# Mixture-of-experts stage: first choice of rows from the router's counts, row-tiled combine, last sums in other banks

### Which function is being tuned?

```python
def hierarchical_moe(h, w_grp, b_grp, w_exp, b_exp, w_gate_up, w_down):
    xt = h.reshape(N, D)
    grp_prob = jax.nn.softmax((xt @ w_grp).astype(jnp.float32) + b_grp, axis=-1)
    grp_w, grp_idx = lax.top_k(grp_prob, 1)
    exp_logits = ((xt @ w_exp).astype(jnp.float32) + b_exp).reshape(N, N_GROUPS, EXPERTS_PER_GROUP)
    exp_logits = jnp.take_along_axis(exp_logits, grp_idx[:, :, None], axis=1)[:, 0]
    top_w, top_idx = lax.top_k(jax.nn.softmax(exp_logits, axis=-1), TOP_K)
    top_w = top_w / jnp.sum(top_w, axis=-1, keepdims=True)
    weights = grp_w * top_w
    expert_id = grp_idx * EXPERTS_PER_GROUP + top_idx
    combine = jnp.zeros((N, N_EXPERTS), jnp.float32).at[jnp.arange(N)[:, None], expert_id].add(weights)
    ...
        gu = jnp.einsum('nd,edf->nef', xt, w_gate_up[sl])
        gate, up = jnp.split(gu, 2, axis=-1)
        act = jax.nn.silu(gate) * up * combine[:, sl, None].astype(gu.dtype)
        y = y + jnp.einsum('nef,efd->nd', act, w_down[sl])
```

### Which lines change?

1. The router. The counts come from three matmuls in fp32r on joined columns instead of five in float32. The small DVE steps are reordered, some waits between independent ones go, the scale of the norm is computed ahead of the copy of the logits, and the copy of the counts ahead of the softmax weights. Item 0 belongs to expert 0, so its `oh` is made from the counts of column 0 (`first_e`) and not from `tab`; `turned_rows(0)` moves from behind the whole table to behind `item`.
2. Down and combine. The four partition groups of the down product now hold the four chunks of columns, and the four parts of the contraction are accumulated in one bank; one copy by ScalarE takes all to `yt` instead of four. The combine then has four matmuls for each tile of tokens that contract over 32 partitions each, into four banks. `down_done` comes once an item. The second tile of tokens of an item is combined behind the first gate-and-up block of the next item.
3. The end. The second tile of the last item goes to banks that are free then (`last_sums`); the output is stored as one block for the first tile and four for the second.

```diff
...
     def __call__(self, ins):
+        self.go(ins)
+        self.eng.wait_ge(self.sem, self.n)
+
+    def go(self, ins):
+
         self.n += 1
         ins.then_inc(self.sem, 1)
-        self.eng.wait_ge(self.sem, self.n)
...
     xg = at("xg", [P, 512], MC)
-    yt = at("yt", [P, 2, 512], MC + 2 * K)
+    yt = at("yt", [P, 512], MC + 2 * K)
     xt = at("xt", [P, 4, P], MC + 6 * K)
...
     wc = at("wc", [P, 2, TT], MC + 13 * K + 512)
+    before_r = at("before_r", [P, P], MC + 14 * K, F32R)
+    ones_r = at("ones_r", [P, P], MC + 14 * K + 512, F32R)
...
         "nsa_act": [("nsa_sd", 1), ("nsa_gates", 1), ("cmp_s", 1), ("cmp_sd", 1), ("cmp_exp", 1)],
-        "router_dve": [("r_hi", 16), ("r_lt", 1), ("r_shift", 1), ("r_onehot", 1), ("overflow_known", 1)],
+        "router_dve": [("r_hi", 16), ("r_lt", 1), ("r_onehot", 1), ("r_shift", 1), ("overflow_known", 1)],
         "router_pe": [("r_turned", 8), ("r_logit", 1), ("r_lturned", 1), ("r_rank", 1)],
...
     ek = rb("ek", [P, TT, 2, NE])
-    e12 = rb("e12", [P, TT, NE])
+    e12 = rb("e12", [P, TT, NE], F32R)
+    first_e = rb("first_e", [P, TT, 1])
     rank = rb("rank", [P, 3, NE])
...
     gfp = rb("gfp", [P, KT])
+    sums = [pj[1][:, 0:512], pj[1][:, 512:1024], px[2][:], px[3][:]]
+    last_sums = [pj[0][:, 0:512], pj[0][:, 512:1024], px[0][:], px[1][:]]
     ahead = [at("ahead0", [P, 4096], HR_AT), at("ahead1", [P, 4096], rb_off[0])]
...
                 else:
-                    sp.wait_ge(S("down_done"), n * 4)
+                    sp.wait_ge(S("down_done"), n)
                 expert_slot(e, s_)
...
         ov = out[0].rearrange("(a p) d -> p a d", p=P)
+
+        sp.wait_ge(S("summed"), (nov + NE) * 8)
+        sp.dma_start(ov[:, 0, :], x_sb[:, 0, :]).then_inc(S("out_done"), 16)
         for c in range(4):
-            sp.wait_ge(S("summed"), (nov + NE) * 8 + (2 * c - 4))
-            sp.dma_start(ov[:, :, c * 512:(c + 1) * 512], x_sb[:, :, c * 512:(c + 1) * 512]).then_inc(S("out_done"), 16)
-        sp.wait_ge(S("out_done"), 64)
+            sp.wait_ge(S("summed"), (nov + NE) * 8 + c + 1)
+            sp.dma_start(ov[:, 1, c * 512:(c + 1) * 512], x_sb[:, 1, c * 512:(c + 1) * 512]).then_inc(S("out_done"), 16)
+        sp.wait_ge(S("out_done"), 80)
         sp.wait_ge(S("gates_out0"), 16 * 6)
...
             act.activation(sgm[:], px[1][:, 256:512].rearrange("p (h c) -> p h c", h=2)[:, :, 0:64], ACT.Sigmoid).then_inc(S("sig_done"), 1)
-            for c in range(4):
-                act.wait_ge(S("down_done"), n * 4 + (c + 1))
-                act.activation(yt[:, c % 2, :], pj[1][:, c % 2 * 512:(c % 2 + 1) * 512], ACT.Copy).then_inc(S("y_ready"), 1)
+            act.wait_ge(S("down_done"), n + 1)
+            act.activation(yt[:], pj[0][:, 0:512], ACT.Copy).then_inc(S("y_ready"), 1)
...
         pe.wait_ge(S("r_onehot"), V("r_onehot") + 1)
-        pe.matmul(px[0][:, 0:NE], C("before"), e12[:, 0, :], start=True, stop=True)
-        pe.matmul(px[0][:, NE:2 * NE], C("ones"), e12[:, 0, :], start=True, stop=False)
-        pe.matmul(px[0][:, NE:2 * NE], C("before"), e12[:, 1, :], start=False, stop=True)
-        pe.matmul(px[0][:, 2 * NE:3 * NE], C("ones"), e12[:, 0, :], start=True, stop=False)
-        pe.matmul(px[0][:, 2 * NE:3 * NE], C("ones"), e12[:, 1, :], start=False, stop=True).then_inc(S("r_rank"), 1)
+        e01 = e12[:].rearrange("p a e -> p (a e)")
+        pe.matmul(px[2][:, 0:2 * NE], before_r[:], e01, start=True, stop=False, skip_group_check=True)
+        pe.matmul(px[2][:, NE:3 * NE].rearrange("p (a e) -> p a e", a=2), ones_r[:], over(e12[:, 0, :], 1, [P, 2, NE]),
+                  start=False, stop=False, skip_group_check=True)
+        pe.matmul(px[2][:, 2 * NE:3 * NE], ones_r[:], e12[:, 1, :], start=False, stop=True, skip_group_check=True).then_inc(S("r_rank"), 1)
...
             pe.wait_ge(S("n2_x"), 2)
+            if type(n) is not int or n > 1:
+                pe.wait_ge(S("y_ready"), n - 1)
             pe.wait_ge(S("oh_ready"), n + 1)
...
-        def combine(n, c):
-
-            pe.wait_ge(S("y_ready"), n * 4 + (c + 1))
-            for tt in range(TT):
-                pe.wait_ge(S("summed"), n * 8 + (2 * c + tt + 1))
-                pe.matmul(px[2 + tt][:], ohwt[:, tt * P:(tt + 1) * P], yt[:, c % 2, :], start=True, stop=True).then_inc(S("combined"), 1)
+        def combine(n, tt):
+
+            for c in range(4):
+                pe.wait_ge(S("summed"), n * 8 + (4 * tt + c + 1))
+                mm = pe.matmul(sums[c], ohwt[c * 32:(c + 1) * 32, tt * P:(tt + 1) * P], yt[c * 32:(c + 1) * 32, :], start=True, stop=True)
+            mm.then_inc(S("combined"), 1)
...
                     mm.then_inc(S(f"used{s_}"), 1)
+
+                if s_ == 0 and peeled != 0:
+                    combine(n - 1, 1)
             choose_rows(n + 1)
...
             pe.wait_ge(S("act_ready"), n + 1)
-
+            for f in range(4):
+                g, h = f // 2, f % 2
+                if h == 0:
+                    pe.wait_ge(S(f"expert{4 + g}"), (n + 1) * 16)
+                for c in range(4):
+                    mm = pe.matmul(pj[0][c * 32:(c + 1) * 32, 0:512], act_t[:, h, g * 32:(g + 1) * 32],
+                                   RING[:, 4 + g, h * 2048 + c * 512:h * 2048 + (c + 1) * 512], start=f == 0, stop=f == 3)
+            mm.then_inc(S("down_done"), 1)
             pe.wait_ge(S("ohwt_ready"), n + 1)
-            for c in range(4):
-                for f in range(4):
-                    g, h = f // 2, f % 2
-                    if c == 0 and h == 0:
-                        pe.wait_ge(S(f"expert{4 + g}"), (n + 1) * 16)
-                    mm = pe.matmul(pj[1][f * 32:(f + 1) * 32, c % 2 * 512:(c % 2 + 1) * 512], act_t[:, h, g * 32:(g + 1) * 32],
-                                   RING[:, 4 + g, h * 2048 + c * 512:h * 2048 + (c + 1) * 512], start=True, stop=True)
-                mm.then_inc(S("down_done"), 1)
-                if c:
-                    combine(n, c - 1)
-            combine(n, 3)
+            pe.wait_ge(S("y_ready"), n + 1)
+            combine(n, 0)
         choose_rows(0)
...
         item_pe(1, 1)
-        item_loop(pe, item_pe, 2)
+        nov = item_loop(pe, item_pe, 2)
+        pe.wait_ge(S("xt_ready"), nov + (NE + 1))
+        for c in range(4):
+            mm = pe.matmul(last_sums[c], ohwt[c * 32:(c + 1) * 32, P:2 * P], yt[c * 32:(c + 1) * 32, :], start=True, stop=True)
+        mm.then_inc(S("combined"), 1)
...
-        link(dve.tensor_copy(gl8[:], over(C("padmax"), 1, [P, TT, 8])))
+        def mark_rows(n):
+
+            dve.tensor_tensor(oh[:], over(C("slot4")[:, 0:SLOTS], 1, [P, TT, SLOTS]),
+                              tab[:, 0, :, bass.ds(n, 1)].to_broadcast([P, TT, SLOTS]), ALU.is_equal).then_inc(S("oh_ready"), 1)
+
+        def turned_rows(n):
+
+            dve.wait_ge(S("x_turned"), n + 1)
+            dve.tensor_tensor(xt[:].rearrange("p j (q s) -> p j q s", q=4), px[0][:].rearrange("p (j q s) -> p j q s", j=4, q=4),
+                              gfp[:].rearrange("p (q j) -> p j q", q=4).unsqueeze(3).to_broadcast([P, 4, 4, 32]), ALU.mult).then_inc(S("xt_ready"), 1)
+
+        link.go(dve.tensor_copy(gl8[:], over(C("padmax"), 1, [P, TT, 8])))
+        link.go(dve.tensor_copy(before_r[:], C("before")))
+        link(dve.tensor_copy(ones_r[:], C("ones")))
         r_gain_dve(dve, 3)
-        dve.wait_ge(S("r_logit"), V("r_logit") + 1)
-        dve.tensor_copy(ltb[0:NROUTE, :], px[3][0:NROUTE, 0:T]).then_inc(S("r_lt"), 1)
         dve.wait_ge(S("n2_sq"), 8)
...
         rstd_dve(dve, link, "n2")
+        dve.wait_ge(S("r_logit"), V("r_logit") + 1)
+        dve.tensor_copy(ltb[0:NROUTE, :], px[3][0:NROUTE, 0:T]).then_inc(S("r_lt"), 1)
         dve.wait_ge(S("r_lturned"), V("r_lturned") + 1)
         dve.wait_ge(S("router_in"), 80)
-        for tt in range(TT):
-            link(dve.scalar_tensor_tensor(lg[:, tt, :], px[0][:, tt * 64:tt * 64 + NROUTE], stat[:, 8 + tt:9 + tt], brt[:], ALU.mult, ALU.add))
+        link.go(dve.scalar_tensor_tensor(lg[:, 0, :], px[0][:, 0:NROUTE], stat[:, 8:9], brt[:], ALU.mult, ALU.add))
+        link(dve.scalar_tensor_tensor(lg[:, 1, :], px[0][:, 64:64 + NROUTE], stat[:, 9:10], brt[:], ALU.mult, ALU.add))
         link(dve.tensor_copy(gl8[:, :, 0:NG], lg[:, :, 0:NG]))
-        for tt in range(TT):
-            link(dve.max(mx8[:, tt, 0, :], gl8[:, tt, :]))
-            link(dve.max_index(ix8[:, tt, 0, :], mx8[:, tt, 0, :], gl8[:, tt, :]))
+        link.go(dve.max(mx8[:, 0, 0, :], gl8[:, 0, :]))
+        link(dve.max(mx8[:, 1, 0, :], gl8[:, 1, :]))
+        link.go(dve.max_index(ix8[:, 0, 0, :], mx8[:, 0, 0, :], gl8[:, 0, :]))
+        link(dve.max_index(ix8[:, 1, 0, :], mx8[:, 1, 0, :], gl8[:, 1, :]))
         link(dve.tensor_copy(ixf[:, :, 0:1], ix8[:, :, 0, 0:1]))
-        link(dve.tensor_tensor(ohg[:], over(C("iota32")[:, 0:NG], 1, [P, TT, NG]), ixf[:, :, 0:1].to_broadcast([P, TT, NG]), ALU.is_equal))
```

(67 more changed lines are left out.)

### What does the profiler show before the change?

How to read it: one execution, slowest core, us unless ns; L and a number is a source line. 1 busy time by engine, 2 the same in 40 slices (tenths; PEclk the granted TensorE clock), 3 DMA queues, 4 the chain that set the end, 5 groups by cost and what they waited for, 6 DMA issues and landing times.

```text
span 1743.3 us, 27301 instructions
## 1 busy us (share of the span) xinstructions
PE 1563.6 (90%) x10756; PEld 938.1 (54%) x10756; DVE 616.9 (35%) x1088; ACT 575.8 (33%) x945; POOL 620.9 (36%) x482
## 2 busy tenths in 40 slices
PE   6999999999999999994988888988888989898988
PEld 5998888888877878872333232323232323232322
DVE  2461333446666625014332222222232223232323
ACT  5552454454454456433221211121212121212111
POOL 4895887687888889960000000000000000000000
PEclk9999999999999999996999898989898989898989
DMA  7853454444454488954999999999999999999996
GB/s 273 234 207 132 168 183 170 157 169 145 154 196 169 135 274 327 335 188 172 401 429 427 429 429 429 428 427 430 429 428 427 430 429 428 427 430 429 428 428 279
DMA packets 110871, 549.59 MB, mean 315 GB/s; under 512 B 19620, under 2 KB 21976, under 8 KB 85592
## 3 DMA queue, kind: packets, MB, share of 16 engines
q1 hardware_dynamic: 110552, 548.69, 79.4%
q10 hardware_dynamic: 256, 0.03, 0.0%
HBM read 540.28 MB, written 8.39 MB: 315 GB/s over the span
## 4 chain that ended last, share of the span: by engine, by line
PE 56%; DMA 32%; DVE 5%; ACT 2%; issue 2%; SPq 1%; POOL 1%; ACTq 0%; DVEq 0%
DMA ring<-in_w_down 31%; PE pj L463 24%; PE pj L1684 10%; PE px L1644 8%; PE pj L470 7%; PE px L1166 1%; PE px L1661 1%; SPq L1453 1%; POOL wr L427 1%; DVE zb L1132 1%; DMA ring<-in_w_in 1%; PE px L959 1%; DVE st L1180 1%; DVE wbuf L1101 1%; PE px L889 1%
## 5 line engine op out<-in xcount | busy, mean ns | idle before, releaser
L427 POOL TENSOR_TENSOR wr<-ring,wr 128x512 fp32r<-128x512 f32 (+1 forms) x472 | 617.1, 1336 | 152.6 <-ACT wr L422 147.5
L463 PE MATMUL pj<-wr,hr 128*128 128x512 f32 x1920 | 453.3, 393 | 2.7 <-ACT wr L422 1.4
L463 PEld LDWEIGHTS pj<-wr,hr 128*128 128x128 f32 x1920 | 355.7, 188 | 80.5 <-issue 5.0
L422 ACT ACTIVATE wr<-ring 128x512 fp32r<-128x512 f32 (+1 forms) x480 | 285.4, 616 | 253.4 <-PE pj L463 160.7
L1684 PE MATMUL pj<-ring,act_t 128*32 128x512 f32 x1024 | 213.3, 766 | 104.3 <-DVE ohwt L1826 49.0
L1832 DVE TENSOR_TENSOR x_sb<-x_sb,px 128x512 f32<-128x512 f32 x256 | 176.1, 688 | 337.0 <-PE px L1644 337.0
L1644 PE MATMUL px<-yt,ohwt 128*128 128x512 f32 x512 | 261.9, 640 | 0.0
L1661 PE MATMUL px<-ring,xt 128*32 128x256 f32 x4032 | 242.6, 392 | 13.4 <-DMA ring<-in_w_gate_up 12.3
L1661 PEld LDWEIGHTS px<-ring,xt 128*32 128x32 f32 x4032 | 128.6, 109 | 134.8 <-DMA ring<-in_w_gate_up 25.5
L1579 ACT ACTIVATE yt<-pj 128x512 f32<-128x512 f32 x128 | 76.4, 597 | 362.8 <-PE pj L1684 362.8
L1644 PEld LDWEIGHTS px<-yt,ohwt 128*128 128x128 f32 x512 | 89.4, 200 | 195.1 <-issue 102.8
(11 more groups left out here) (326 smaller groups left out, 882.9 us busy)
## 6 DMA issues: line engine op xcount, KB each, us to landing
ring<-in_w_gate_up SPq DMA_DIRECT2D x126, 2048.0 KB, 21.9
ring<-in_w_down SPq DMA_DIRECT2D x64, 2048.0 KB, 15.2
ring<-in_w_in SPq DMA_DIRECT2D x44, 2048.0 KB, 8.0
ring<-in_w_out SPq DMA_DIRECT2D x8, 2048.0 KB, 10.6
ring<-in_w_branch SPq DMA_DIRECT2D x8, 1024.0 KB, 6.4
gsb<-gates_d SPq DMA_DIRECT2D x12, 512.0 KB, 7.0
ring<-in_w_branch SPq DMA_DIRECT2D x8, 512.0 KB, 6.7
ahead<-in_w_gate_up SPq DMA_DIRECT2D x2, 2048.0 KB, 7.9
```

What stands on the lines that cost most here:

```text
L422: act.activation(half(hi), src, ACT.Copy).then_inc(S("split_hi"), 1)
L427: e.tensor_tensor(half(lo), src, half(hi).bitcast(F32), ALU.subtract).then_inc(S(done), 1)
L463: mm = pe.matmul(bank[:, tt * 512:(tt + 1) * 512], a_(ah, tt), wu[wh], start=first and n == 0, stop=last and n == 2)
```

### What were the times without the change?

| | |
|---|---|
| time, median of 3 runs | 1742.28 us (1742.11 to 1743.79) |
| profiled execution, its own time | 1745.15 us |
| span of the profile | 1743.3 us |
| PE busy | 1563.6 us (90%) |
| PE weight load busy | 938.1 us (54%) |
| DVE busy | 616.9 us (35%) |
| ACT busy | 575.8 us (33%) |
| POOL busy | 620.9 us (36%) |
| bytes moved by DMA | 549.59 MB, 315 GB/s over the span |
| chain that ended last | PE 56%, DMA 32%, DVE 5%, ACT 2% |
| the largest parts of the chain by line | DMA ring<-in_w_down 31%, PE L463 24%, PE L1684 10%, PE L1644 8% |

### What was predicted before the run?

The prediction took the weight stream to bound the expert stage, so time could come only from where it stands still: 11.7 + 2 + 3.5 = 17.2 us off 1742.3 gives 1725.1 us, predicted as 1725, range 1720 to 1732.

### Faster or slower?

Faster: a run takes 0.96% less time than it did.

The changed kernel took 1729.03 us (median of 7 runs, 1726.59 to 1734.19), beside 1744.02 us for the kernel before in the same series (7 runs, 1742.11 to 1750.65). The ratio is 0.9904, 95% interval 0.9883 to 0.9925: 0.75 to 1.17% faster. The two medians lie 15.0 us apart, and the ratio makes it 16.7 us of 1744. The profiled execution took 1727.01 us, its span is 1725.1 us, 18.2 us under that of before.

The account below looks back on a forecast made before the run.

Parts of the forecast that it names:

- Work saved inside an expert buys nothing: Expert stage from the second item on: weights bound it at 427 to 430 GB/s, so PE, ACT and DVE savings gain nothing.
- Head: Router to first expert: xt moves from 813.65 to about 802 us, so the weight stream restarts 11.7 us earlier.
- the scale of the norm: Router: it comes some 2 us earlier, and with it h2, the softmax weights and item.
- a copy of the counts: Router: it leaves the chain to the first expert's input, 0.4 us.
- The standstill in the stream around the second expert: Window 850:870, DMA share 0.89: the stop, read as down blocks freed late, goes; 2 us gained.
- Tail: Last down product to last sum falls from 13.9 to 11.6 us; with a half as large last store, 3.5 us gained.
- the half of the down product behind the last landing: Tail: counted as two cold rounds of down, 3.4 us.
- the sums: Tail: eight sums of 0.75 us each, 6.0 us.
- The last store: End of the kernel: half as large, counted within the tail's 3.5 us.
- The feared case: Expert stage: row-tiled matmuls don't overlap, second tile's combine delays blocks; 31 items take 1 us more each, 1756 us; slower 0.03.

### Why was the prediction right, and where one of its terms was off?

The main cause first: the expert stage is bound by the stream of weights, and the kernel became faster by the time that this stream stands still. It now restarts 11.4 us earlier behind the router, it loses its standstill around the second expert (2.8 us), and the end behind it is 2.0 us shorter. Together 16.3 us; the rest of the 18.2 us between the two profiled spans arose in the mixing stage, which the change doesn't touch. By all runs the ratio is 0.9904 (0.9883 to 0.9925), about 17 us of 1744. The forecast time, 1725.1 us, lies 3.9 us under the median of 1729.03; 1.7 of these come from its base, 1742.28 us of three runs, where the seven of the same series have 1744.02.

- **Work saved inside an expert buys nothing: right.** PE's busy time in 800 us of the stage fell from 690 to 535 us and the rate stayed at 428 to 429 GB/s; with the down product made twice PE was 605 us busy, and the stream took 904.8 us as against 904.7. By the Trainium skill, "Perfetto Trace Analysis", section Roofline, a single core that is active alone is bounded by its 16 DMA engines at about 435 GB/s. The traces agree, with 427 to 430 GB/s in every full slice of the stage.
- **Head, 11.7 us forecast: right.** The start of the first expert's input moved from 31.57 to 19.90 us behind the mixing stage, 11.67 us, and the first reload of a block by 11.41. With this first choice made from the table again and everything else kept, that input came at 29.04 us and the kernel took 8.6 us more; so 9.1 us of the head are the way past the table. The other 2.5 are the scale of the norm, forecast at some 2 us and measured at 2.1, and a copy of the counts that left the chain, forecast at 0.4 and measured at 0.46.
- **The standstill in the stream around the second expert, 2 us forecast: right, also in its cause.** It was put down to down blocks freed late. It measured 2.8 us. The second pair of down blocks was issued 42.4 us behind the first reload, with some 39 us of blocks ahead of it; in the changed kernel it was 35.4 us. With the new down product and combine alone, the router as before, the standstill was gone. With the new router alone it stayed and came to 5.6 us; 2.2 of the 2.8 us on top go with the granted clock in the first expert, which was lower in that execution (3.56 us for the first half of its down product and not 1.93).
- **Tail, from the last block to the end, 3.5 us forecast: mis-sized, it was 2.0.** The sum had 11.6 us from the last down product to the last addition. Counted from the landing of the last block it was 13.0 us: 2.2 for the down product, 0.9 for the copy with its gaps, 1.5 for the four matmuls, 2.5 for four sums, then 3.5 in which VectorE waits, then 2.5 for four sums. This wait is the step that failed: the sum had put it at nothing. The matmuls of the second tile stand behind the end of the loop over the experts, and TensorE had a stop of 3.8 us there; behind it the granted clock was 0.50 and the four matmuls took 2.1 us, not 1.5. Before, that end lay behind the last matmul, where nobody waited for it. Two terms were too large and hid part of it: the half of the down product behind the last landing ran at full granted clock (1.00) in 2.2 us, not 3.4, and the sums took 0.62 us each and not 0.75. The last store, from the last addition to the end, gave 1.1 us (2.9 against 4.0).
- **The feared case, row-tiled matmuls one after another and blocks released later by the second tile's combine: did not come.** The four matmuls, each with 32 rows and a bank of its own, started within 0.4 us and were through in 1.5 us, where two of 128 rows took 1.98 us before. The Trainium skill, "TensorEngine Tiling (Array Packing)", section Key Properties, says that different tiles can load weights and multiply in parallel; the trace agrees. Nor were blocks held back: from the first reload to the last landing it was 904.7 us, before 907.5.

The total of 17.2 us came close to the 16.3, in part by luck: the standstill gave 0.8 us more than counted, the head 0.3 less and the tail 1.5 less, and in the tail itself two terms that were too large by 2.2 us together stood against the missing wait of 3.5.

### What carries over to other kernels?

Where the DMA engines are full, look for the stretches in which they aren't: behind what restarts them, around the first blocks, and behind the last landing. A shorter way to the first release of a buffer starts the stream earlier by its full length (11.4 us here). Whether the stream then flows is another matter: each further block must be issued before the blocks ahead of it are through, and down blocks freed 3 us too late cost 2.8 us. And what is moved across the end of a loop in the program meets the loop's own exit: ask of the last item what stands between its last two instructions, not only what they cost.

### What did the runs show that was not expected?

- The exit from the loop over the experts, with the read of a register and a branch behind it, stopped TensorE for 3.5 to 3.9 us in each of four kernels that have work behind it; in a fifth, with the read moved ahead of the loop, it was 3.0 us. The Trainium skill, "Advanced Engine Details and Errata", section Control Flow Timing, gives about 108 ns for a compare-and-branch. The 3.0 us are far above a single one; they include the end of the loop, and what else is in them no run here shows.
- After the router, in which TensorE is mostly idle and its granted clock stands at 0.50 (1.2 GHz), the clock rose to full ahead of the first product of the first expert in one kernel and during it in the others. From the start of that expert's input to the first reload of a block it was 2.83 us in one kernel and 4.05 to 4.45 in the six others, with the same instructions. And with the new router alone the granted clock fell again to 0.50 in the first expert's down product, which the kernel with both parts ran at 1.00. A difference of one or two microseconds between two single traces can be this and not the edit.
